# Sixteen-head attention in a two-layer transformer kernel: 64-row and 64-column products in place of zero-padded ones

## The edit

Scores of the two late units of a pair become two products of 64 rows into two PSUM banks, one for each head. An early unit now holds the same head of the two pairs of a group, in two products of 64 rows and 256 columns. Values become products with 64 output columns, into the upper or lower 64 partitions of the result. Keys and values lose their zeros, and GpSimd its memsets. ScalarE now makes all copies of turned probabilities, in groups of three units; the turned probabilities have three buffers instead of two. The first scores come before the compressed scores, the compressed transposes behind unit 2 and the compressed values behind unit 4's transposes. The two barriers become waits on single semaphores, and the output projection waits for its input by halves.

```diff
-        n_kp = A("n_kp", [P, 2, NSA_G, 2, SEQ])
+        n_kp = A("n_kp", [P, 2, NSA_G, SEQ])
-        n_vp = A("n_vp", [P, TT, 2, NSA_G, 3, NSA_DH])
+        n_vp = A("n_vp", [P, TT, 2, NSA_G, NSA_DH])
-        n_pT = B("n_pT", [P, 2, 4, P])
+        n_pT = B("n_pT", [P, 3, 4, P])
...
+                        if j == 0 and ready is not None:
+                            ready(kb)
...
-                for pair in (2 * g, 2 * g + 1):
-                    units += [(g, pair, 1, 0), (g, pair, 1, 1), (g, pair, 0, None)]
+                for head in range(2):
+                    units += [(g, 2 * g + head, 1, 0), (g, 2 * g + head, 1, 1), (g, None, 0, head)]
...
+            def scores_late(i):
+                g, pair = units[i][0:2]
+                if i >= 3:
+                    pe.wait_ge(nsa_exp, i - 1)
+                for head in range(2):
+                    nc.tensor.matmul(PS[:, (i + head) % 3, :], query(pair, 1, head),
+                                     n_kp[64 * head:64 * head + 64, :, g, :], start=True, stop=False,
+                                     skip_group_check=True)
+                for head in range(2):
+                    masked(i + head)
+
+            def scores_early(i):
+                g, head = units[i][0], units[i][3]
+                if i >= 3:
+                    pe.wait_ge(nsa_exp, i - 2)
+                bank = PS[:, i % 3, :].rearrange("p (s a n) -> p s a n", s=2, a=2)
+                for a in range(2):
+                    nc.tensor.matmul(bank[:, :, a, :], query(2 * g + a, 0, head),
+                                     n_kp[64 * head:64 * head + 64, :, g, 0:P], start=(a == 0), stop=False,
+                                     skip_group_check=True)
+                masked(i)
...
+            def values_late(i):
+                g, pair = units[i][0:2]
+                pe.wait_ge(nsa_pt, i + 2)
+                for b in range(4):
+                    for head in range(2):
+                        last = nc.tensor.matmul(nsa_place(pair, 1, head), n_vp[:, b % 2, b // 2, g, :],
+                                                n_pT[:, (i + head) % 3, b, :], start=(i == 0 and b == 0),
+                                                stop=(b == 3), skip_group_check=True)
+                last.then_inc(nsa_pv, 2)
...
+            def values_early(i):
+                place = PS[64 * head:64 * head + 64, 4 + g, :].rearrange("p (a t q) -> p a t q", a=2, t=TT)[:, :, 0, :]
+                for b in range(2):
+                    last = nc.tensor.matmul(place, n_vp[:, 0, b, g, :], n_pT[:, i % 3, 2 * b:2 * b + 2, :],
+                                            start=False, stop=(b == 1), skip_group_check=True)
...
+            scores_late(0)
+            scores_early(2)
+            pe.wait_ge(cmp_built, BUILT_CV)
+            compressed_scores()
+            for i in range(count):
                 turn_probs(i)
-                if i + 3 < len(units):
-                    scores(i + 3)
-                over_values(i - 1)
-            over_values(len(units) - 1)
+                if i % 3 == 0 and i:
+                    values_early(i - 1)
+                if i % 3 == 1 and i + 2 < count:
+                    scores_late(i + 2)
+                if i == 4:
+                    compressed_values()
+                if i % 3 == 2:
+                    if i + 3 < count:
+                        scores_early(i + 3)
+                    values_late(i - 2)
+                if i == 2:
+                    compressed_turn()
+            values_early(count - 1)
...
+            def turned_probs(i):
+                act.wait_ge(nsa_turned, i + 1)
+                if i >= 3:
+                    act.wait_ge(nsa_pv, i - 2)
+                nc.scalar.activation(n_pT[:, i % 3].rearrange("p b q -> p (b q)"), PS[:, 3, :],
+                                     ACT.Copy).then_inc(nsa_pt, 1)
...
+            for i in range(0, count, 3):
+                turned_probs(i)
+                turned_probs(i + 1)
+                if i >= 6 and i % 6 == 0:
+                    result(i // 6 - 1)
+                turned_probs(i + 2)
+                if i + 3 < count:
+                    for k in range(3):
+                        probs(i + 3 + k)
...
+            for i in range(0, count, 3):
+                scaled(i)
...
+                scaled(i + 1)
+                scaled(i + 2)
+                if i + 3 < count:
+                    for k in range(3):
+                        top(i + 3 + k)
...
-            end()
-            pe.wait_ge(pool_steps, 1)
             nsa_attention_tensor(pe)
-            end()
-            out_and_norm_tensor(pe, l_nsa_out, th, tl, 1)
+            out_and_norm_tensor(pe, l_nsa_out, th, tl, 1, ready=lambda kb: pe.wait_ge(nsa_out_lo, 2 * kb + 2))
```

More of the change, by code:

```diff
@@ L563, in open_tensor, with halves_tensor @@
                     beside(n)
-        def halves_tensor(pe, l, xh, xl, bank, c0=0, opened=False, free=None, between=None, low=same):
+        def halves_tensor(pe, l, xh, xl, bank, c0=0, opened=False, free=None, between=None, low=same, ready=None):
             nk = len(l.groups)
@@ L1004, in norm_half, with out_and_norm_tensor @@
             shift_half(tt)
-        def out_and_norm_tensor(pe, l, xh, xl, layer, c0=0, opened=False, low=same):
+        def out_and_norm_tensor(pe, l, xh, xl, layer, c0=0, opened=False, low=same, ready=None):
             def first_half(tt, n):
@@ L1010, in first_half @@
                     half_turn_tensor(pe, 1 + 2 * layer, tokens(X), normed_by(pe, 4 * layer), (0,))
-            halves_tensor(pe, l, xh, xl, in_order, c0, opened, None, first_half, low)
+            halves_tensor(pe, l, xh, xl, in_order, c0, opened, None, first_half, low, ready)
         def out_and_norm_scalar(act, l, layer):
@@ L1861, in nsa_kv_evacuate @@
                     nc.scalar.activation(n_k[:, tt, 256 * (j - 1):256 * j], acc[:, 0:256], ACT.Copy)
-                    nc.scalar.activation(n_vp[:, tt, j - 1, :, 1, :], acc[:, 256:512].rearrange(
+                    nc.scalar.activation(n_vp[:, tt, j - 1, :, :], acc[:, 256:512].rearrange(
                         "p (g d) -> p g d", g=NSA_G), ACT.Copy).then_inc(acc_free, 1)
@@ L1904, in block_program @@
         COPIED_KS, COPIED_KW, COPIED_Q0, COPIED_GK, COPIED_Q1, COPIED_GV = range(1, 7)
-        BUILT_PE, BUILT_K, BUILT_V, BUILT_KS, BUILT_KW, BUILT_H, BUILT_HR = range(1, 8)
+        BUILT_PE, BUILT_K, BUILT_V, BUILT_KS, BUILT_KW, BUILT_H, BUILT_CKP, BUILT_HR, BUILT_CV = range(1, 10)
         ROTATED_KC, ROTATED_KS, ROTATED_KW, ROTATED_Q0, ROTATED_Q1 = range(RET_H + 1, RET_H + 6)
@@ L1994, in nsa_beside_scalar @@
                     for half in range(2):
-                        last = nc.scalar.activation(n_kp[0:64, seg, half:NSA_G:2, 0, :],
+                        last = nc.scalar.activation(n_kp[0:64, seg, half:NSA_G:2, :],
                                                     pair[64 * half:64 * half + 64], ACT.Copy)
@@ L2048, in nsa_beside_vector @@
                     for half in range(2):
-                        last = nc.vector.tensor_copy(n_kp[64:128, seg, half:NSA_G:2, 1, :],
+                        last = nc.vector.tensor_copy(n_kp[64:128, seg, half:NSA_G:2, :],
                                                      pair[64 * half:64 * half + 64])
@@ L2059, in nsa_beside_vector @@
                     rows = slice(64 * b, 64 * b + 64)
-                    o(nc.vector.tensor_copy(n_ckp[rows, :, b, :],
-                                            PS[rows, 7, 384:444].rearrange("p (g n) -> p g n", g=NSA_G)))
+                    o.then(nc.vector.tensor_copy(n_ckp[rows, :, b, :],
+                                                 PS[rows, 7, 384:444].rearrange("p (g n) -> p g n", g=NSA_G)))
+                hand(dve, cmp_built)
             if n == 14:
@@ L2070, in nsa_beside_vector @@
                 dve.wait_ge(cmp_turned, CMP_W2V)
-                o(nc.vector.tensor_tensor(
+                o.then(nc.vector.tensor_tensor(
                     n_cv[0:60], PS[0:60, 4, 0:256].rearrange("p (g d) -> p g d", g=NSA_G).unsqueeze(2).broadcast_to(
@@ L2118, in nsa_seg_bank, with nsa_place, query, masked @@
             return PS[:, i % 3, :].rearrange("p (k n) -> p k n", n=w)
-        def nsa_place(pair, tt):
+        def nsa_place(pair, tt, head):
             at = (pair % 2) * SEQ + tt * P
-            return PS[:, 4 + pair // 2, at:at + P]
+            return PS[64 * head:64 * head + 64, 4 + pair // 2, at:at + P]
         def nsa_attention_tensor(pe):
             units = nsa_units()
[L2128 to L2134, removed]
+            count = len(units)
+            def query(pair, tt, head):
+                return n_qT[64 * head:64 * head + 64, pair, tt * P:(tt + 1) * P]
+            def masked(i):
                 n, w = nsa_segs(units[i])
@@ L2148, in turn_probs @@
                 last.then_inc(nsa_turned, 1)
-            def over_values(i):
-                g, pair, tt, side = units[i]
-                pe.wait_ge(nsa_pt, i + 1)
```

(113 more changed lines are left out.)

## The computation

```python
NSA_HEADS, NSA_GROUPS, NSA_DH, SEQ, Q_BLOCK = 16, 4, 64, 256, 128
s = jnp.einsum('bgrqd,bgnd->bgrqn', qb, k_cmp).astype(jnp.float32)
p_cmp = masked_softmax(s, cmp_end[None, :] <= t[:, None])
o_cmp = jnp.einsum('bgrqn,bgnd->bgrqd', p_cmp.astype(dt), v_cmp)
...
s = jnp.einsum('bgrqd,bgqkd->bgrqk', qb, ks).astype(jnp.float32)
p = masked_softmax(s, (key_pos <= t[:, None])[:, :, None])
o_slc = jnp.einsum('bgrqk,bgqkd->bgrqd', p.astype(dt), vs)
...
s = jnp.einsum('bgrqd,bgkd->bgrqk', qb, kw).astype(jnp.float32)
p = masked_softmax(s, wmask)
o_win = jnp.einsum('bgrqk,bgkd->bgrqd', p.astype(dt), vw)
o = gb[..., 0:1] * o_cmp + gb[..., 1:2] * o_slc + gb[..., 2:3] * o_win
...
return o @ w_out
```

## Baseline

| | before |
|---|---|
| three runs | 1504.21, 1506.16, 1510.08 us |
| the profiled execution's own time, its span | 1504.57 us, 1502.8 us |
| busy in the span: PE, PEld, DVE, ACT | 94%, 78%, 76%, 62% |
| chain that ended last: PE, DVE, ACT, DMA | 78%, 11%, 4%, 3% |
| 605 to 618 us: PE busy, granted clock | 11.64 us, 0.50 |
| 618 to 630 us: PE busy, granted clock | 10.64 us, 0.83 |
| 645 to 660 us: PE, DVE, ACT busy, granted clock | 14.88, 11.93, 9.74 us, 1.00 |

### One profiled run, no edit

How to read it: one execution, slowest core, us unless ns; L and a number is a source line. 1 busy time by engine, 2 the same in 40 slices (tenths; PEclk the granted TensorE clock), 3 DMA queues, 4 the chain that set the end, 5 groups by cost and what they waited for, 6 DMA issues and landing times.

```text
span 1502.8 us, 18865 instructions
## 1 busy us (share of the span) xinstructions
PE 1407.5 (94%) x7382; PEld 1178.7 (78%) x7382; DVE 1138.1 (76%) x1367; ACT 926.6 (62%) x1082; POOL 83.4 (6%) x84
## 2 busy tenths in 40 slices
PE   7999997999999799999799999968999999799998
PEld 5877876888888577777688888857778887699986
DVE  4775666999999865587699999986667456568872
ACT  4454535988998443464499989954545664555561
POOL 0000000000000000000000000000476000000000
PEclk9999997999999899799699999998999999899999
DMA  9554553999999745302299999984545433556551
GB/s 346 174 161 147 191 173 119 389 370 405 380 392 409 255 158 162 112 1 103 91 389 374 392 385 391 398 319 137 168 141 168 145 136 123 172 168 196 177 177 41
DMA packets 127582, 343.16 MB, mean 228 GB/s; under 512 B 9165, under 2 KB 15997, under 8 KB 110973
## 3 DMA queue, kind: packets, MB, share of 16 engines
q1 hardware_dynamic: 121632, 331.57, 60.9%
q10 hardware_dynamic: 5852, 10.29, 2.1%
HBM read 340.79 MB, written 1.05 MB: 227 GB/s over the span
## 4 chain that ended last, share of the span: by engine, by line
PE 78%; DVE 11%; ACT 4%; DMA 3%; issue 3%; PEldq 0%; ACTq 0%; PEld 0%; DVEq 0%
PE PS L654 23%; PE PS L1252 16%; PE PS L503 8%; PE PS L579 6%; DVE wlo L468 5%; PE PS L559 4%; PE PS L1291 3%; PE PS L1241 2%; ACT whi L462 2%; DMA raw<-in_moe_w_gate 2%; PE PS L638 2%; PE PS L1326 2%; PE PS L2133 1%; PE PS L1322 1%; PE PS L706 1%
## 5 line engine op out<-in xcount | busy, mean ns | idle before, releaser
L468 DVE TENSOR_TENSOR wlo<-raw,whi 128x2048 fp32r<-128x2048 f32 x314 | 708.1, 2279 | 132.9 <-ACT whi L462 127.2
L462 ACT ACTIVATE whi<-raw 128x2048 fp32r<-128x2048 f32 x314 | 589.7, 1898 | 42.0 <-PE PS L559 17.1
L1252 PE MATMUL PS<-whi,xg 128*128 128x512 f32 x512 | 205.6, 402 | 0.0
L1252 PE MATMUL PS<-wlo,xg 128*128 128x512 f32 x512 | 200.5, 392 | 0.0
L654 PE MATMUL PS<-whi,th 128*128 128x512 f32 (+1 forms) x496 | 197.5, 398 | 0.5 <-DVE wlo L468 0.5
L654 PE MATMUL PS<-whi,tl 128*128 128x512 f32 (+1 forms) x496 | 195.5, 394 | 0.0
L654 PE MATMUL PS<-wlo,th 128*128 128x512 f32 (+1 forms) x496 | 193.8, 391 | 0.0
L654 PEld LDWEIGHTS PS<-whi,th 128*128 128x128 f32 x496 | 93.7, 189 | 22.7 <-issue 2.2
L1252 PEld LDWEIGHTS PS<-whi,xg 128*128 128x128 f32 x512 | 96.4, 188 | 18.6
L1252 PEld LDWEIGHTS PS<-wlo,xg 128*128 128x128 f32 x512 | 96.3, 188 | 18.5
L654 PEld LDWEIGHTS PS<-whi,tl 128*128 128x128 f32 x496 | 93.7, 189 | 21.4
(11 more groups left out here) (403 smaller groups left out, 2364.9 us busy)
## 6 DMA issues: line engine op xcount, KB each, us to landing
raw<-in_moe_w_gate SPq DMA_DIRECT2D x64, 1024.0 KB, 7.6
raw<-in_moe_w_up SPq DMA_DIRECT2D x64, 1024.0 KB, 8.3
raw<-in_moe_w_down SPq DMA_DIRECT2D x64, 1024.0 KB, 7.7
raw<-in_w_in SPq DMA_DIRECT2D x32, 1024.0 KB, 5.2
raw<-in_ret_w_in SPq DMA_DIRECT2D x24, 1024.0 KB, 5.2
raw<-in_w_up SPq DMA_DIRECT2D x20, 1024.0 KB, 5.1
raw<-in_w_down SPq DMA_DIRECT2D x10, 1024.0 KB, 5.0
raw<-in_ret_w_out SPq DMA_DIRECT2D x8, 1024.0 KB, 5.0
```

The lines of the kernel that those rows point to most:

```text
L462: nc.scalar.activation(s.whi[:, high, 0:kc, 0:wide], s.raw[:, slot, 0:kc, 0:wide], ACT.Copy).then_inc(s.hi_done, 1)
L468: nc.vector.tensor_tensor(s.wlo[:, slot, 0:kc, 0:wide], s.raw[:, slot, 0:kc, 0:wide], s.whi[:, high, 0:kc, 0:wide], ALU.subtract).then_inc ...
L1252: last = nc.tensor.matmul(PS[:, bank, :], stationary(c), w[:, q, c, :], start=(start and c == 0 and k == 0), stop=(stop and c == KC - 1 an ...
```

## A guess before measuring

The prediction took TensorE to bound the stretch before the output projection. Most of its 11 us saving was not cashed; 2.5 us at the start plus 1.5 us at the end made 4 us, about 1502 us, range 1494 to 1510.

## Measured

About level: a run takes 0.41% more time than it did.

The changed kernel took 1513.37 us (median of 20 runs, 1507.76 to 1524.47), the kernel before 1507.14 us in the runs beside it. The ratio is 1.0041, 95% interval 1.0026 to 1.0057: slower by about 6 us. The profiled execution took 1518.40 us, 5 us above the median, so its trace shows a long one of these runs.

What follows compares the result with a forecast made beforehand.

Steps and rivals of the forecast that it cites:

- Step 1: Late products on TensorE: 64-row pairs overlap; scores take about 1.05 instead of 1.72 us, values about 1.0 instead of 1.8.
- Step 2: TensorE's work in the attention: about 1.4 us saved in each group of three units, 11 us in all, mostly not cashed.
- Step 3: Steady loop of three units, with ScalarE's exponentials and copies and TensorE's transposes: about 7.1 us, as long as the old one.
- Step 4: Start of the attention: scores begin at once, not behind a barrier and 7.04 us of compressed scores; 2.5 us counted.
- Step 5: End of the attention: starting the output projection beside the last result gives 1.5 us.
- The other side: Grouped loop costs 8.2 us, not 7.1, as transposes and copies wait; adds 8 us, ends near 1510; slower had 0.13.

## Looking back

### Why the prediction was wrong

**Outcome.** Foreseen were 1502 us and a gain of 4 us; measured were 1513.4 us and a loss of 6 (ratio 1.0041, 1.0026 to 1.0057). The range ended at 1510.

**The main cause** is that the change takes work off TensorE and puts waiting in its place, twice. At the start, the first three units' scores now stand in front of the compressed scores, and VectorE works the compressed softmax in front of most of the scaling that the transposes need. So TensorE, which has only transposes left to do, was busy 1.62 us of the 6 us behind the compressed scores (4.64 before, in the same window). Its clock stayed at half until about 638 us instead of 622, and the transposes of unit 6 (counted from 0) came 43.4 us after the last product of the stage before instead of 33.4. In the steady part, a group of three units runs through a loop over TensorE and VectorE that takes 7.44 or 8.05 us, and units 6 to 21 took 39.0 us instead of 36.0. Only the end gained 2.4 us (5.5 instead of 7.9). In the traces the attention took 88.0 instead of 77.3 us, 10.7 of the 13.8 us by which the spans differ; a second trace of the same start (only a VectorE subtraction was moved, behind unit 6) took 39.8 us to unit 6 instead of 43.4, and with that start the attention would lose 7.0 us, near the 6 us of the medians (an estimate). With the compressed branch put back in front and a VectorE subtraction of 0.68 us taken out of the loop, nothing else undone, the kernel took 1508.1 us, ratio 1.0014 (0.9996 to 1.0032). Of this, the place of the branch is worth about 2.5 us (the mean of three pairs of kernels that differ by it alone, about 0.3 to 4.8 us), and the subtraction 1.8 us in the traces.

**Step 1, the products overlap: right.** A late pair of scores was foreseen at 1.05 us and took 1.06; the late values were foreseen at 1.0 and took 1.02. The Trainium skill's page "TensorEngine Tiling (Array Packing)", under Key Properties, says that different tiles work in parallel, and the 1.06 us against 1.72 for the two in turn agree.

**Step 2, 1.4 us saved in each group: too much.** The fixed cost near 0.2 us was counted for the late products only. The early scores, whose two products of 256 columns lie on the same rows, did not overlap (two on different rows took 0.63 us in the other layer) and went from 0.86 to 1.06 us; the early values went from 0.89 to 1.01 and the three masks from 0.47 to 0.88 us. From unit 6 to unit 21 TensorE's busy time fell from 35.63 to 33.46 us, so by 0.43 us in each group of three. The same section of that page says that a change of the tiling mode drains TensorE. It gives no time; the extra 0.1 to 0.2 us would fit such a drain, but no run here separates it from other costs of small products.

**Step 3, the loop keeps the old pace at 7.1 us: right in kind, mis-sized, and on another chain.** It was built from ScalarE's exponentials and copies: its terms add up to 7.0 us without the scores that it also put between the transposes, and it did not say how much of their 1.3 us counts in the 7.1. The chain that sets it goes through TensorE's transposes, early values and scores, VectorE's maxima and VectorE's scaling: 5.7 us on TensorE, 1.7 us on VectorE, and 0.6 us more in every other group, where VectorE's subtraction for a finished head group stands in it. That is 7.44 and 8.05 us, 7.8 on average, against 7.2 for three units of the kernel before. With the subtraction moved into VectorE's idle time all groups took 7.44 us, 1.8 us less for five. With three of every four late value products left out, 0.65 us of TensorE's work in a group, the two groups at full clock still took 8.05 us (one run): the amount of TensorE's work was not what set them. The compressed values did stay exposed, 3.77 us on the chain, as foreseen.

**Step 4, the start gains 2.5 us: wrong, and the largest error.** The sum took the barrier and the 7.04 us of compressed scores off the front and treated the softmax behind them as a short delay. Instead the start lost 10.0 us in the trace of the changed kernel and 6.4 us in the second trace of the same code. The compressed scores stayed in front of every transpose: units 0 to 2 needed VectorE, which took unit 0 in the middle of the softmax and the others after it. In three traces with this order TensorE stood idle 7.46 to 7.47 us up to unit 6, against 2.70 us before, so 4.8 us of the loss are waiting; with the branch in front the idle time was 3.24 and 2.49 us. The rest, 5.3 and 1.7 us in the two traces, is busy time at half clock, and the clock was left out of the sum: it was read as half around the compressed scores, without asking what it would do afterwards. In the kernel before, it rose at 622 us; in the changed kernel it stayed at half until about 638 us, in the second trace until 633. With only the first three units' scores padded back to 128 rows, in the order of the change, the clock was 1.00 from 616 to 622 us, and then, with TensorE waiting behind the softmax, fell to 0.55 and was 0.50 in the window after that; the total stayed at 1512.1 us. With the compressed branch in front but 64-row scores, most of the waiting was gone, but the clock stayed at half until about 637 us all the same, and unit 6 came after 39.6 us.

**Step 5, the end gains 1.5 us: right in kind, 2.4 measured.**

**The other side, as it was foreseen** (a loop of 8.2 us, ending near 1510), was half of the story: the loop cost 3.0 us, not 8, and the start was not thought of.

**What stays open** is what the clock costs the median, and what brings it back. Over the 20 runs of the changed kernel time and mean clock go together (correlation -0.91, 1.1 us per 0.001 of mean clock, 0.951 to 0.964), and its mean clock was 0.958; the kernel before had 0.962 in the runs beside the experiments. But with the compressed branch in front, padding the first scores raised the mean clock from 0.958 to 0.962 and lowered the ratio only from 1.0027 to 1.0017, intervals that overlap; and eleven dense filler products in the idle time left the total at 1514.2 us. That 64-row scores keep the clock at half is not shown either: in the one run with late values left out, whose start is that of the changed kernel, the clock was back at 613 us behind the same 64-row scores.

### What to carry to other kernels

Before work is taken off the busiest engine, write down the loop that the new order makes, engine by engine, with every instruction that stands in front of another in program order: if that loop is as long as the old work, the saving becomes idle time. Work that only fills the front (here a small branch with a serial softmax) is best started first, so that its serial part runs beside the other units' products; here that was worth about 2.5 us. Products that gained nothing from packing got slower beside packed ones (early scores 0.86 to 1.06 us, masks 0.47 to 0.88), so count them in before packing the others.

### What the runs showed of the hardware beside that

- Two 64-row fp32 products of 512 columns on different rows and into different banks took 1.06 us, one product of 128 rows 0.86 us; two 64-row products of 256 columns on the same rows also took 1.06 us.
- When the clock came back at the start differed between traces of the same code. With 64-row scores first it was 0.50 from 610 to 622 us and back at about 638 us in one trace, at 633 us in another, and at 613 us in a third, where it fell again by 617 us. With the first scores as 128-row products at the same place (one trace) it was 1.00 from 616 to 622 us, and 0.55 in the next window, in which TensorE waited for VectorE.
- In one run less work went with a lower clock: without three quarters of the late values the windows of the steady part showed granted clocks of 0.72 to 1.00, where the full kernel had 1.00 throughout.
